# Adding up the routed rows inside the expert stage's program: reads behind the scatters, sums by two engines, rows stored by columns

**Trace summary.** The page is one execution under the profiler, slowest core; times in us unless marked ns, Lnnn a source line. Parts: engine busy times, 40 slices in busy tenths (PEclk is TensorE's granted clock), DMA queues, the critical chain, the costliest instruction groups (busy, mean ns, idle before and its releaser), DMA issues. The chain is left out here.

```text
span 2533.2 us, 39454 instructions
## 1 busy us (share of the span) xinstructions
PE 2237.6 (88%) x16101; PEld 1190.0 (47%) x16101; DVE 765.4 (30%) x1724; ACT 469.9 (19%) x1026; POOL 215.7 (9%) x265
## 2 busy tenths in 40 slices
PE   6999599897999999999747989698899999999964
PEld 4874265595533333333235766478633333333333
DVE  3452367514211111111174312541511111111118
ACT  2120244303211111111103112100411111111100
POOL 0000100000111111111100000000011111111100
PEclk8999698898999999999978999889999999999987
DMA  7310576503899999999472310030599999999945
GB/s 259 111 45 23 184 267 217 200 1 130 328 412 404 399 421 390 381 413 400 189 282 68 67 50 17 0 100 10 233 360 393 407 400 420 378 397 393 391 171 230
DMA packets 163296, 629.63 MB, mean 249 GB/s; under 512 B 44928, under 2 KB 54944, under 8 KB 113452
## 3 DMA queue, kind: packets, MB, share of 16 engines
q1 hardware_dynamic: 133484, 548.81, 56.0%
q0 software_dynamic: 28384, 76.08, 7.7%
q10 hardware_dynamic: 1248, 2.23, 0.2%
HBM read 593.40 MB, written 62.87 MB: 259 GB/s over the span
## 5 line engine op out<-in xcount | busy, mean ns | idle before, releaser
L1455 PE MATMUL ps<-w,hgT 128*32 128x512 f32 x6016 | 674.1, 600 | 37.4 <-issue 31.2
L1455 PEld LDWEIGHTS ps<-w,hgT 128*32 128x32 f32 x6016 | 192.2, 111 | 448.1 <-issue 433.1
L1471 PE MATMUL ps<-w,hidT 128*32 128x512 f32 x3008 | 342.2, 595 | 2.9 <-DVE y L1585 1.9
L1578 DVE SCALAR_TENSOR_TENSOR hidq<-ps,gate,silu 128x256 f32<-128x256 f32 x94 | 45.5, 484 | 586.3 <-ACT silu L1544 577.7
L1544 ACT ACTIVATE silu<-ps 128x256 f32<-128x256 f32 x92 | 35.2, 383 | 823.3 <-PE ps L1455 823.3
L1471 PEld LDWEIGHTS ps<-w,hidT 128*32 128x32 f32 x3008 | 88.5, 109 | 187.1 <-issue 185.7
L1325 POOL DMA_INDIRECT hg<-h_rows,from_row x92 | 93.2, 1013 | 929.7 <-DVE gate L1573 876.5
L1585 DVE COPY y<-ps 128x512 f32<-128x512 f32 x92 | 63.6, 692 | 338.4 <-PE ps L1471 338.4
L416 PE MATMUL ps<-hT,ring 128*128 128x272 f32 x512 | 123.0, 399 | 10.0 <-DMA ring<-in_ab_w_in_dram 10.0
L1447 PEld LDWEIGHTS ps<-ident,hg 128*128 128x128 f32 x768 | 82.2, 141 | 82.3 <-issue 82.3
L1867 PE MATMUL ps<-hT,ring 128*128 128x272 f32 x512 | 120.6, 398 | 0.0
(11 more groups left out here) (360 smaller groups left out, 2339.8 us busy)
## 6 DMA issues: line engine op xcount, KB each, us to landing
w<-in_exp_w_dram SPq DMA_DIRECT2D x384, 1024.0 KB, 14.4
modw<-in_w_mod_dram SPq DMA_DIRECT2D x40, 1024.0 KB, 5.1
yt<-y_pairs SPq DMA_DIRECT2D x8, 4096.0 KB, 15.6
ring<-in_ab_w_in_dram SPq DMA_DIRECT2D x6, 2048.0 KB, 8.8
slab<-in_w_mod_dram SPq DMA_DIRECT2D x4, 2048.0 KB, 21.5
ring<-in_c_w_in_dram SPq DMA_DIRECT2D x4, 2048.0 KB, 11.9
w<-in_ab_w_out_dram SPq DMA_DIRECT2D x1, 4096.0 KB
h_rows<-htok SPq DMA_DIRECT2D x8, 512.0 KB, 3.4
```

Source lines behind the costliest of these rows:

```text
L1455: last = pe.matmul(flat(UP)[UNIT * j:UNIT * j + UNIT, :].rearrange("p (a n) -> p a n", a=2), hgT[:, k, UNIT * j:UNIT * j + UNIT], w13[slot ...
L1471: last = pe.matmul(flat(Y[half])[UNIT * j:UNIT * j + UNIT, :], hidT[:, k, UNIT * j:UNIT * j + UNIT], w2[slots[j]][:, k, half * 512:half * ...
```

**Timings so far.**

| what | value |
|---|---|
| time, median of 3 runs | 2542.26 us (2541.18 to 2553.86) |
| the profiled execution's own time | 2534.9 us |
| its span | 2533.2 us |
| mean granted clock of TensorE | 0.934 |
| PE busy | 2237.6 us (88%) |
| DVE busy | 765.4 us (30%) |
| ACT busy | 469.9 us (19%) |
| POOL busy | 215.7 us (9%) |
| HBM read, written | 593.40 MB, 62.87 MB (259 GB/s) |

**Task.**

```python
s = sigmoid(h @ router_w)
_, idx = top_k(s + router_b, 8)
g = take_along_axis(s, idx)
g = g / sum(g) * 2.5
for each row and each of its 8 experts e:
    hid = silu(h @ w1[e]) * (h @ w3[e])
    y += (hid @ w2[e]) * g
routed = y
shared = (silu(h @ s1) * (h @ s3)) @ s2
x = x + modulation * (routed + shared)
```

**Modification.** The slots of the weights become parts of two tiles, so that tiles of `y_pairs` can be read into them. SP issues the reads of `y_pairs` at the end of its part of `experts`, when all scatters have landed, in eight half tiles of 2 MB (four of the eight parts of 128 rows) with a place of their own each, the eighth excepted. VectorE adds the four parts of a half tile in two steps. TensorE adds the two halves in PSUM while it turns them, on top of the shared expert's product, so that VectorE adds to `xT` once per tile and column block. ScalarE and VectorE write each result row ordered by columns (`p j` to `j p`) when they copy it out of PSUM, and GpSimd orders `w2s` in the same way during `dispatch`. In the last layer `xT` is turned back tile by tile, copied by ScalarE, and stored from the two `y` tiles. The blocks `combine` and `store` go.

```diff
+        g.w2s_raw = poshot[:].rearrange("p b j m -> p b (j m)")
+        w2_turned = g.sem("w2_turned")
...
+                pool.wait_ge(g.w2_in, 16)
+                pool.tensor_copy(g.w2s[:].rearrange("p k (j m) -> p k j m", j=KT),
+                                 g.w2s_raw.rearrange("p k (m j) -> p k j m", j=KT)).then_inc(w2_turned, 1)
...
                 hot_columns(0)
+                dve.wait_ge(w2_turned, 1)
                 hot_places(0)
...
+def slot_views(slots, n):
+
+    ups = [slots[:, i, 0:2 * KT * DE].rearrange("p (a k n) -> p a k n", a=2, k=KT) for i in range(n)]
+    downs = [slots[:, i, 2 * KT * DE:SLOT].rearrange("p (k n) -> p k n", k=2) for i in range(n)]
+    return ups, downs
...
+        u = Sums(g, l, g.early_slots[:], late_slots[:], y)
...
+        def by_column(row, half):
+
+            return row.rearrange("t (j p) -> t j p", j=KT)[:, :, 64 * half:64 * half + 64]
+
+        def by_row(out):
+
+            return out.rearrange("t (p j) -> t j p", j=KT)
...
+                sp.wait_ge(put[0], 16 * (NQ // 2))
+                sp.wait_ge(put[1], 16 * (NQ // 2))
+                sp.wait_ge(x_put, 16 * m)
+                sums_sync(g, u, sp)
...
+                pe.wait_ge(x_act, m)
+                pe.wait_ge(x_dve, m)
+                sums_tensor(g, u, pe)
...
-                    act.activation(y[q % 2][:, 0:512], flat(Y[0]), ACT.Copy).then_inc(y_act, 1)
+                    act.activation(by_column(y[q % 2], 0), by_row(flat(Y[0])), ACT.Copy).then_inc(y_act, 1)
...
+                if u.last_layer:
+                    sums_scalar(g, u, act)
...
-                    dve.tensor_copy(y[q % 2][:, 512:1024], flat(Y[1])).then_inc(y_dve, 1)
+                    dve.tensor_copy(by_column(y[q % 2], 1), by_row(flat(Y[1]))).then_inc(y_dve, 1)
...
-def combine(g, l):
...
+                sums_vector(g, u, dve)
+
+
+ORDER = [4, 0, 1, 2, 3]
+SPACE = {4: 3, 0: 0, 1: 1, 2: 2, 3: 3}
+STORES = [0, 1, 4, 2, 3]
+ROOM = {0: 0, 1: 1, 4: 0, 2: 2, 3: 3}
+
+
+class Sums:
+
+
+    def __init__(self, g, l, early, late, rows):
+        self.l, self.last_layer, self.rows = l, l == 1, rows
+        flat_early = early.rearrange("p s c -> p (s c)")
+        flat_late = late.rearrange("p s c -> p (s c)")
+        spots = [flat_early[:, 4096 * i:4096 * i + 4096] for i in range(4)] + [
+            flat_late[:, 4096 * i:4096 * i + 4096] for i in range(3)]
+        spots.append(spots[0])
+        self.yt = [s.rearrange("p (a b d) -> p a b d", a=2, b=2) for s in spots]
+        self.ys = flat_early[:, 16384:18432].rearrange("p (j d) -> p j d", j=8)
+        self.ys_in, self.summed, self.part, self.part_sample, self.t_part, self.t_done, self.res = (g.sem(x) for x in (
+            "ys_in", "summed", "part", "part_sample", "t_part", "t_done", "res"))
+        self.y_in = [g.sem(f"y_in{i}") for i in range(8)]
+        self.turned, self.copied = g.sem("turned_back"), g.sem("copied")
+        self.stored = [g.sem("stored0"), g.sem("stored1")]
+
+
+def space(g, tt, j):
+
+    n = TILES[tt][1]
+    return g.ps[:, SPACE[tt], j * n:(j + 1) * n]
+
+
+def sums_sync(g, u, sp):
+
+    O = g.O
+    pair_rows = g.y_pairs.rearrange("(j t) d -> t j d", j=8)
+    pair_half = g.y_pairs.rearrange("(a b t) d -> t a b d", a=2, b=4)
+    for q in range(4):
+        sp.dma_start(u.ys[q * TS:(q + 1) * TS], pair_rows[TP:T, :, q * 256:(q + 1) * 256]).then_inc(u.ys_in, 16)
+    for i in range(8):
+        tt, h = divmod(i, 2)
+        t0 = TILES[tt][0]
+        if i == 7:
+            sp.wait_ge(u.t_part, 1)
+        for a in range(2):
+            sp.dma_start(u.yt[i][:, a], pair_half[t0:t0 + P, a, 2 * h:2 * h + 2]).then_inc(u.y_in[i], 16)
+    if u.last_layer:
+        for i, tt in enumerate(STORES):
+            t0, n = TILES[tt]
+            sp.wait_ge(u.copied, 2 * i + 2)
+            dst = O["y_prompt"][0, t0:t0 + n, :] if tt < 4 else O["y_sample"][0]
+            sp.dma_start(dst, u.rows[i % 2][0:n]).then_inc(u.stored[i % 2], 16)
+        sp.wait_ge(u.stored[0], 48)
+        sp.wait_ge(u.stored[1], 32)
+
+
+def sums_tensor(g, u, pe):
+
+    def shared_down(tt):
+
+        t0, n = TILES[tt]
+        per_bank = 512 // n
+        for j in range(KT):
+            for k in range(2):
+                pe.matmul(space(g, tt, j), g.w2s[:, k, j * P:(j + 1) * P], g.hid[:, k, t0:t0 + n],
+                          start=(j % per_bank == 0 and k == 0), stop=False)
+
+    def turn_sample():
+
+        pe.wait_ge(u.summed, 1)
+        for j in range(KT):
+            q, odd = divmod(j, 2)
+            last = pe.matmul(space(g, 4, j), u.ys[:, 0, odd * P:(odd + 1) * P], g.ident[:, q * TS:(q + 1) * TS],
+                             start=False, stop=(j == KT - 1))
+        last.then_inc(u.t_done, 1)
+
+    def turn(tt):
+
+        for h in range(2):
+            i = 2 * tt + h
+            pe.wait_ge(u.summed, i + 2)
+            for j in range(KT):
+                last = pe.matmul(space(g, tt, j), u.yt[i][:, 0, 0, j * P:(j + 1) * P], g.ident[:],
+                                 start=False, stop=(h == 1 and j % 4 == 3))
+            last.then_inc(u.t_part if h == 0 else u.t_done, 1)
+
+    def turn_back(i):
+
+        tt = STORES[i]
+        t0, n = TILES[tt]
+        pe.wait_ge(u.res, KT * (ORDER.index(tt) + 1))
+        if tt == 4:
+            pe.wait_ge(u.copied, 2)
+        for half in range(2):
+            for j in range(4):
+                last = pe.transpose(g.ps[0:n, ROOM[tt], half * 512 + j * P:half * 512 + (j + 1) * P],
+                                    g.xT[:, half * 4 + j, t0:t0 + n], g.ident[:])
+            last.then_inc(u.turned, 1)
+
+    shared_down(4)
+    shared_down(0)
+    turn_sample()
+    shared_down(1)
+    shared_down(2)
+    turn(0)
+    pe.wait_ge(u.res, KT)
+    shared_down(3)
+    turn(1)
+    turn(2)
+    if u.last_layer:
+        turn_back(0)
+    turn(3)
+    if u.last_layer:
+        for i in range(1, 5):
+            turn_back(i)
+
+
+def sums_scalar(g, u, act):
+
+    for i, tt in enumerate(STORES):
+        n = TILES[tt][1]
+        if i >= 2:
+            act.wait_ge(u.stored[i % 2], 16 * (i // 2))
+        for half in range(2):
+            act.wait_ge(u.turned, 2 * i + half + 1)
+            act.activation(u.rows[i % 2][0:n].rearrange("t (p k) -> t k p", k=KT)[:, half * 4:half * 4 + 4],
+                           g.ps[0:n, ROOM[tt], half * 512:half * 512 + 512].rearrange("t (k p) -> t k p", k=4), ACT.Copy
+                           ).then_inc(u.copied, 1)
+
+
+def sums_vector(g, u, dve):
+
+    def sample_rows():
+
+        ys = u.ys
+        dve.wait_ge(u.ys_in, 64)
+        dve.tensor_tensor(ys[:, 0:4], ys[:, 0:4], ys[:, 4:8], ALU.add).then_inc(u.part_sample, 1)
+        dve.wait_ge(u.part_sample, 1)
+        dve.tensor_tensor(ys[:, 0:2], ys[:, 0:2], ys[:, 2:4], ALU.add).then_inc(u.part_sample, 1)
+        dve.wait_ge(u.part_sample, 2)
+        dve.tensor_tensor(ys[:, 0], ys[:, 0], ys[:, 1], ALU.add).then_inc(u.summed, 1)
+
+    def add_up(i):
+
+        y = u.yt[i]
+        dve.wait_ge(u.y_in[i], 32)
+        dve.tensor_tensor(y[:, 0], y[:, 0], y[:, 1], ALU.add).then_inc(u.part, 1)
+        dve.wait_ge(u.part, i + 1)
+        dve.tensor_tensor(y[:, 0, 0], y[:, 0, 0], y[:, 0, 1], ALU.add).then_inc(u.summed, 1)
+
+    def take(i):
+
+        tt = ORDER[i]
+        t0, n = TILES[tt]
+        gr = 1 if tt == 4 else 0
+        dve.wait_ge(u.t_done, i + 1)
+        for j in range(KT):
+            dve.scalar_tensor_tensor(out=g.xT[:, j, t0:t0 + n], in0=space(g, tt, j),
+                                     scalar=g.modT[:, u.l, 5, j, gr:gr + 1], in1=g.xT[:, j, t0:t0 + n],
+                                     op0=ALU.mult, op1=ALU.add).then_inc(u.res, 1)
+
+    sample_rows()
+    for i in range(4):
+        add_up(2 * i)
+        take(i)
+        add_up(2 * i + 1)
+    take(4)
+    dve.wait_ge(u.res, 5 * KT)
...
-        combine(g, l)
-
-
-def store(g):
...
-        store(g)
```

More of the change, by code:

```diff
@@ L959 @@
 ROW = D + NE
+SLOT = 2 * KT * DE + 2 * D
 NO_ROW = float(1 << 20)
@@ L1149, in _ @@
                 shared_up(1, w3, 0, up3, range(KT))
-                pe.wait_ge(g.w2_in, 16)
+                pe.wait_ge(w2_turned, 1)
             @block.scalar
@@ L1317, in load_down @@
 def load_down(g, l, sp, slot, e, done=None):
-    sp.dma_start(g.w2[slot][:], expert_weights(g, l, "exp_w2", e).rearrange("(p k) n -> p k n", k=2)
+    sp.dma_start(g.w2[slot], expert_weights(g, l, "exp_w2", e).rearrange("(p k) n -> p k n", k=2)
                  ).then_inc(done or g.down_in[slot], 16)
@@ L1332, in experts @@
     with ExitStack() as c:
-        for i in range(EARLY_SLOTS, SLOTS):
-            g.w13.append(g.sb(f"w13{i}", [P, 2, KT, DE], c))
-            g.w2.append(g.sb(f"w2{i}", [P, 2, D], c))
+        late_slots = g.sb("late_slots", [P, SLOTS - EARLY_SLOTS, SLOT], c)
+        ups, downs = slot_views(late_slots, SLOTS - EARLY_SLOTS)
+        g.w13, g.w2 = g.w13 + ups, g.w2 + downs
```

(34 more changed lines are left out.)

**Estimate beforehand.** At the layers' ends it took a pause, then the reads of y_pairs, narrowly ahead of VectorE's additions, as the bound, not TensorE. Savings of 21 us per layer and 5 in the tail, 47 us, gave 2495 us, 8 in 10 between 2483 and 2513.

**Effect.** The kernel now needs 1.5% less time.

The changed kernel takes 2507.55 us (median of 4 runs, 2503.61 to 2508.69), the kernel before 2545.06 us (median of 4, 2541.18 to 2553.86). The ratio is 0.9851, with a 95% interval of 0.9824 to 0.9877: 37.5 us or 1.5% faster. The profiled execution took 2506.45 us with a span of 2504.7 us.

A forecast was written before the change was run, and what follows sets the result against it.

The forecast's parts named there:

- The pause: Second layer, last scatter's issue (2440.14) to first read (2451.76): first read expected at about 2446, 6 us sooner.
- What binds the sums: End of each layer's expert stage: per half tile, about 5.1 us of reading against VectorE's 4.6 us; reads bind narrowly.
- the length of the reads: Reads of y_pairs, second layer: about 17.3 MB at 400 to 415 GB/s is 43 us; all in near 2446 + 45 = 2491.
- The term for the small first reads: Reads of y_pairs: a small tile besides four of 4096 KB, counted within about 17.3 MB at the full-slice rate.
- After the last half tile: End of the second layer's sums: 3.5 us of sums, about 1 of turning, 2.2 of adding, ending at 2498.
- The tail: After the second layer's last addition: four of five tiles' turning and most stores overlap, about 9 us of 13.9 left, 5 saved.
- The rival: Strided copies by columns delay TensorE over 0.6 us in each of 94 blocks, 56 us, about 2551 us; slower: chance 0.02.
- remark that nothing waits for them directly: Copies by columns may cost more each, but VectorE idles 338.4 us before 92 such copies and nothing waits directly.

**Why the prediction was right in its direction and too high in its gain.**

The time was forecast at 2495 us with a range of 2483 to 2513 us; it is 2507.55 us. The gain was put at 47 us and is 37.5 us. It has three causes, and the two large ones are about equal; the third is a tail (from the last addition to the end of the span) that is 3.6 us shorter.

The main cause, in two parts: the reads of `y_pairs` start 8.4 us sooner in each layer since they no longer wait for the end of the expert stage's program block, where GpSimd spends 7.66 us on a DRAIN, the instruction that ends its part of the block (16.8 us together), and the stretch from the first read to the last addition shrinks by 9.1 and 7.2 us because VectorE has less to add per tile than the reads take (16.2 us). Both are shown by runs. With the block put back alone the kernel took 2530.61 us and the pause was 11.6 us, not 3.2 (the pauses are 16.8 of the 23 us that this costs; the rest is not explained); with the reads moved alone in the kernel before it took 2530.76 us, 15.6 us less than before. With VectorE's additions put back, and the turning back held until all of them were done, it took 2538.51 us, and the stretch went from 58.6 and 60.4 us to 68.9 and 67.3 us.

- **The pause.** Forecast: the first read 6 us sooner, as the scatter lands 3.2 us after issue. Measured: 8.4 us sooner. The read goes out as the scatter lands, 3.2 us after its issue; the 2 to 3 us allowed on top of that were not there, and the rest of the old pause was not the scatter but the wait for GpSimd's DRAIN.
- **What binds the sums.** Forecast: the reads, narrowly, 5.1 us a half tile against 4.6 us of VectorE. Right: from the third half tile on VectorE waits 1.2 to 1.6 us for DMA before every second one, and two of them take 10.24 us (2469.08 to 2479.32). With VectorE's old share of the work a tile took 12.45 us with no wait for DMA. The room made no difference that can be seen: with places for only four half tiles the kernel took 2508.31 us, and the stretch 58.7 and 59.2 us.
- **The step that failed: the length of the reads.** Forecast: 17.3 MB at the full rate, all in 45 us after the first read. Measured: VectorE began the last half tile 50.8 us after it. The term for the small first reads was too small twice: they are 1 MB, not about 0.5, and they move at about 205 GB/s. Without them the first half tile was there 8.9 us after the first read instead of 14.4 us, VectorE began the last one after 45.2 us, and the kernel took 2496.4 us. So they cost 5.6 us, where 0.5 MB at 410 GB/s (an estimate) is 1.2. The rest lies before the first bytes: of those 8.9 us the 2 MB of the half tile take 5.1 at 410 GB/s, which leaves 3.8 where the forecast had allowed 2 or so. In the kernel before the same small reads were paid for as well, so they are no loss of the change; the forecast reckoned with a gain there that the change does not bring.
- **After the last half tile.** Forecast: 3.5 + 1 + 2.2 = 6.7 us. Measured: 7.8 us in the first layer and 9.6 us in the second. Turning the last half took 2.05 and 3.79 us, not 1: as products that add in PSUM it is 16 instructions in the trace, where turning a tile in the kernel before was 8, 1.16 us at 2490.60. The windows view of the changed kernel (stretch, its length, PE, PEld, DVE, ACT and POOL busy with counts, granted clock, DMA share, GB/s) gives the reason for the difference between the layers:

```profile
1317.70:1320.00 2.30, 2.05 (x16) 1.86 (x16) 0.16 (x1) 0.00 (x0) 0.00 (x0) 1.00 0.00 0
2488.40:2492.30 3.90, 3.85 (x18) 3.85 (x19) 0.03 (x1) 0.00 (x0) 0.00 (x0) 0.50 0.02 4
```

  The same 16 instructions (the second stretch has the first two of the turning back besides) ran at a granted clock of 1.00 (2.4 GHz) in the first layer and of 0.50 (1.2 GHz) in the second, after TensorE had stood idle for 2.2 and 3.5 us. The idle time alone does not decide it: with the block put back the same instructions took 2.05 us after 3.48 us of it.
- **The tail.** Forecast: turning and storing of four of the five tiles overlap with the sums, and waits for the two `y` tiles leave 9 us of 13.9. Measured: 10.3 us, near in size but not by that way, so that the size is partly luck. Only one tile was turned back and copied ahead; the other four stand behind the last sums in TensorE's program and were turned back from 2492.03 on, and their eight copies follow one another to the end with a wait of only 0.83 us for a `y` tile. What was gained is the first tile's copies and an earlier start: the other copies begin 1.3 us before the last addition ends (2493.13 against 2494.43), where in the kernel before the first began 1.7 us after it (2520.97 against 2519.31). With all turning back held to the end the tail was 15.0 us.
- **The rival.** It was feared that copies ordered by columns would hold up TensorE. They take 692 ns on VectorE and 597 ns on ScalarE, as before. The forecast's remark that nothing waits for them directly is wrong, since TensorE's next products into the same PSUM wait for both; as the copies grew no longer, this cost nothing.

The size of the gain thus fails on these terms: the pause gave 2.6 us more per layer than forecast, the reads with what follows took 6.9 and 8.7 us more (58.6 and 60.4 us against 45 + 6.7), and the tail 1.3 us more.

**What to carry to other kernels.**

When a stage ends in a scatter and the next begins with reading it back, look at the time between the two issues in the timeline; here the end of a program block in that place was 8.4 of 11.6 us, 7.66 of them a DRAIN of GpSimd on which all engines waited, and issuing the reads in the same program, into buffers that are free by then, took all of it out of the path. When a pause shows no busy engine, look at the view of the line that opens the block, where instructions of the sequencers are listed. Weigh a vector engine's work per tile against the time that the tile takes to read: as soon as it is less, the reads set the pace, and here two tiles of room were then enough. Size the small, first transfer of a queue by its own rate, since all others stand behind it. And when work is to overlap, check that it stands ahead of the wait in its engine's program: four of five tiles' turning back did not.

**What the runs showed of the hardware that was not expected.**

Four reads of 256 KB each, in 1 KB pieces into 32 partitions, kept the DMA engines full at 194 to 214 GB/s, while reads of 1 MB with 4 KB pieces over 128 partitions moved 400 to 415 GB/s. Whether the piece or the 32 partitions halves the rate was not tried. The trace speaks against the size of the piece alone: the same pieces moved 267 GB/s from 2436.25 to 2437.5, 46 ns each in the median, and took 86 ns from 2437.5 to 2439.2; and the 4 KB pieces that ran among them until 2441.5 took 292 ns, not the 164 of later. The Trainium skill, in "DMA: Bandwidth & Descriptors", section "Specifications", names 512 B as the smallest transfer for full rate; these pieces are twice that, and the trace shows half the rate all the same. The Trainium skill, in the section "Why small descriptors are slow (HBM only)" of the same page, gives about 3 cycles of overhead per packet of 32-byte beats. An estimate from that is 35 cycles instead of 32 for 1 KB, which is a tenth, not a half. Both passages speak of a piece's size, not of the number of partitions, so they leave that rival open.

GpSimd's DRAIN at the end of the expert stage's block took 7.66 us in both layers of every kernel that was traced. Where all engines wait for the block's end, in the kernel before and with the block put back, the pause from the last scatter to the first read was 11.6 us; where the reads stand in the same program it was 3.2 us. Other ends of blocks are cheap: some 1.7 us pass between the last addition and the first load of the next stage in the first layer (1322.00 to 1323.71 in the changed kernel, where GpSimd's DRAIN was long over), and 0.5 us between the last addition and the turning back in the kernel before (2519.31 to 2519.81). In the traces GpSimd's DRAIN is as long only in one other block, `dispatch`, with 6.4 to 7.0 us, and at most 0.9 us elsewhere; these two are the blocks in which GpSimd issues DMAs by index (the gathers and scatters of rows). What sets its length no run shows.
